# x loaded and turned ahead of w_ada, the modulation applied in place, and weight pieces of 512 columns

## What was changed

SyncE's queue waits for nothing at its start and brings the 8 tiles of x first, then w_ada. x is scaled, turned and copied raw into h; shift and scale are summed by column quarters of 512 (four row groups of the array side by side, as the later parts of w_ada were), turned by a product with a constant, and put on h in place, tile by tile; the first product with w_in waits for each tile of h. The squares go to the mask's place instead of h's. Angles and mask are worked out after h, in other places of the arena. A ring piece is now 512 rows x 512 columns (2 KB of a row in one packet instead of 1 KB), and two pieces are needed for a product over all rows; in the expert loop four pieces come free together.

```diff
-        ring = sb("ring", [P, RING, KD, PIECE])
+        ring = sb("ring", [P, RING, KQ, HALF])
...
-        mod_row = part(at_h + 6144, 2 * D)[0:1, :]
...
-        tmp = [part(at_u + i * T, T) for i in range(4)]
+        tmp = [part(at_y + i * T, T) for i in range(4)]
+        distance = part(at_u + 3 * T, T).bitcast(I32)
+        places = part(at_trig, T).bitcast(I32)
+        junk = part(at_mask, T)
...
         def columns(w, first):
-            return w[:, first:first + PIECE].rearrange("(k p) n -> p k n", p=P)
+            return [w[q * KQ * P:(q + 1) * KQ * P, first:first + HALF].rearrange("(k p) n -> p k n", p=P) for q in range(2)]
...
-        dense = [(columns(w_ada, i * PIECE), "mod_summed", i + 1) for i in range(8)]
-        ag_pieces = [columns(w_in, first) for first in (0, CH, PIECE, CH + PIECE)]
+        def pieces(w, first, count, signal, used):
+            return [(src, signal, used(i)) for i in range(count) for src in columns(w, first + i * HALF)]
+
+        dense = pieces(w_ada, 0, 4, "mod_summed", lambda i: 2 * (i + 1))
+        ag_pieces = columns(w_in, 0) + columns(w_in, CH)
         ADA2 = len(dense)
-        dense += [(columns(w_ada, (8 + i) * PIECE), "part_summed", i + 1) for i in range(16)]
+        dense += pieces(w_ada, 4 * HALF, 8, "part_summed", lambda i: i + 1)
         QK = len(dense)
-        dense += [(columns(w_in, 2 * CH + i * PIECE), "qkv_summed", min(4 * (i + 1), 24) if i < 4 else 24) for i in range(6)]
+        dense += pieces(w_in, 2 * CH, 3, "qkv_summed", lambda i: 8 * (i + 1))
         OUT = len(dense)
-        dense += [(columns(w_out, i * PIECE), "mixed", TT) for i in range(4)]
+        dense += pieces(w_out, 0, 2, "mixed", lambda i: TT)
...
-            sp.wait_ge(S["small_loaded"], 16 * 12)
+            for t in range(TT):
+                sp.dma_start(x_in[:, t, :], x[t * P:(t + 1) * P, :]).then_inc(rows_loaded[t], 16)
             for n, (src, _, _) in enumerate(dense):
-                if n < TT:
-                    sp.dma_start(x_in[:, n, :], x[n * P:(n + 1) * P, :]).then_inc(rows_loaded[n], 16)
...
-                w, first = (w_gu, (i // 2) * PIECE + (i % 2) * D) if i < 8 else (w_down, (i - 8) * PIECE)
-                return w[bass.ds(e, 1), :, first:first + PIECE].rearrange("a (k p) n -> p (a k) n", p=P)
+                w, first = (w_gu, (i // 4) * HALF + (i // 2 % 2) * D) if i < 8 else (w_down, (i - 8) // 2 * HALF)
+                at = (i % 2) * KQ * P
+                return w[bass.ds(e, 1), at:at + KQ * P, first:first + HALF].rearrange("a (k p) n -> p (a k) n", p=P)
...
-                                    sp.wait_ge(S["pair_summed"], v * FT + 2 * (i // 2 + 1))
+                                    sp.wait_ge(S["pair_summed"], v * FT + 4 * (i // 4 + 1))
...
-            act.wait_ge(S["angles_made"], 1)
-            A.activation(sin_t, tmp[1], ACT.Sin)
-            A.activation(cos_t, tmp[2], ACT.Sin).then_inc(S["sines_made"], 1)
             for t in range(TT):
                 act.wait_ge(rows_loaded[t], 16)
                 if t >= 1:
                     act.wait_ge(S["ssq_made"], t)
-                A.activation(hT[:, 0, :], x_in[:, t, :], ACT.Square, accum_out=ssq[:, t:t + 1]).then_inc(S["ssq_made"], 1)
-
-            act.wait_ge(S["scale1_made"], 1)
-            act.wait_ge(S["ssq_made"], TT)
+                A.activation(junk, x_in[:, t, :], ACT.Square, accum_out=ssq[:, t:t + 1]).then_inc(S["ssq_made"], 1)
             for n in range(0, 2 * KD, 2):
                 g, k = n // KD, n % KD
                 act.wait_ge(S["x_turned"], n + 1)
-                A.activation(hT[:, k, g * HALF:(g + 1) * HALF], half(n % 4), ACT.Identity, scale=scale1[:, k:k + 1],
-                             bias=mod1[:, k:k + 1]).then_inc(S["h_even"], 1)
+                A.copy(hT[:, k, g * HALF:(g + 1) * HALF], half(n % 4)).then_inc(S["raw_even"], 1)
+            for q in (0, 2):
+                act.wait_ge(S["mod_summed"], 2 * q + 2)
+                if q:
+                    act.wait_ge(S["mod_turned"], 1)
+                A.copy(part_sb[0], half(4 + q)).then_inc(S["even_part"], 1)
+            act.wait_ge(S["scale1_made"], 1)
+            for n in range(0, 2 * KD, 2):
+                g, k = n // KD, n % KD
+                act.wait_ge(S["raw_even"], n // 2 + 1)
+                hv = hT[:, k, g * HALF:(g + 1) * HALF]
+                A.activation(hv, hv, ACT.Identity, scale=scale1[:, k:k + 1], bias=mod1[:, k:k + 1]).then_inc(S["h_even"], 1)
+            act.wait_ge(S["angles_made"], 1)
+            A.activation(sin_t, tmp[1], ACT.Sin)
+            A.activation(cos_t, tmp[2], ACT.Sin).then_inc(S["sines_made"], 1)
             for i in range(2 * CT):
                 ct, h = i // 2, i % 2
+                if i == 4:
+                    act.wait_ge(S["zeros_made"], 1)
...
+            def take_raw(n):
+                g, k = n // KD, n % KD
+                dve.wait_ge(S["x_turned"], n + 1)
+                V.tensor_copy(hT[:, k, g * HALF:(g + 1) * HALF], half(n % 4)).then_inc(S["raw_odd"], 1)
+
+            for t in range(TT):
+                dve.wait_ge(S["rstd_made"], t + 1)
+                V.tensor_scalar(x_in[:, t, :], x_in[:, t, :], rstd[:, t:t + 1], None, ALU.mult).then_inc(S["x_scaled"], 1)
+                if t >= 4:
+                    take_raw(2 * (t - 4) + 1)
+            for n in range(9, 2 * KD, 2):
+                take_raw(n)
+            for q in (1, 3):
+                dve.wait_ge(S["mod_summed"], 2 * q + 2)
+                if q == 3:
+                    dve.wait_ge(S["mod_turned"], 2)
+                V.tensor_copy(part_sb[1], half(4 + q)).then_inc(S["odd_part"], 1)
+            dve.wait_ge(S["mod_turned"], 4)
+            link(V.tensor_tensor(mod1[:, :], bank[2][:, 0:2 * KD], cols[:, C_ADA:C_ADA + 2 * KD], ALU.add))
+            link(V.tensor_scalar(scale1[:, :], mod1[:, KD:2 * KD], 1.0, None, ALU.add))
+            V.tensor_tensor(scale1[:, :], scale1[:, :], cols[:, C_MIX:C_MIX + KD], ALU.mult).then_inc(S["scale1_made"], 1)
+            dve.wait_ge(S["scale1_made"], 1)
+            for n in range(1, 2 * KD, 2):
+                g, k = n // KD, n % KD
+                dve.wait_ge(S["raw_odd"], n // 2 + 1)
+                hv = hT[:, k, g * HALF:(g + 1) * HALF]
+                V.tensor_scalar(hv, hv, scale1[:, k:k + 1], mod1[:, k:k + 1], ALU.mult, ALU.add).then_inc(S["h_odd"], 1)
+
+            dve.wait_ge(S["x_turned"], 2 * KD)
+            link(V.tensor_copy(tmp[1], places))
...
-            for t in range(TT):
-                dve.wait_ge(S["rstd_made"], t + 1)
-                V.tensor_scalar(x_in[:, t, :], x_in[:, t, :], rstd[:, t:t + 1], None, ALU.mult).then_inc(S["x_scaled"], 1)
-            for i in range(4):
-                dve.wait_ge(S["mod_summed"], 2 * (i + 1))
-                V.tensor_copy(mod_row[:, i * HALF:(i + 1) * HALF], bank[i][0:1, :]).then_inc(S["mod_copied"], 1)
-            dve.wait_ge(S["mod_turned"], 1)
-            link(V.tensor_tensor(mod1[:, :], bank[2][:, 0:2 * KD], cols[:, C_ADA:C_ADA + 2 * KD], ALU.add))
-            link(V.tensor_scalar(scale1[:, :], mod1[:, KD:2 * KD], 1.0, None, ALU.add))
-            V.tensor_tensor(scale1[:, :], scale1[:, :], cols[:, C_MIX:C_MIX + KD], ALU.mult).then_inc(S["scale1_made"], 1)
-            dve.wait_ge(S["scale1_made"], 1)
-            dve.wait_ge(S["ssq_made"], TT)
-            for n in range(1, 2 * KD, 2):
-                g, k = n // KD, n % KD
-                dve.wait_ge(S["x_turned"], n + 1)
-                V.tensor_scalar(hT[:, k, g * HALF:(g + 1) * HALF], half(n % 4), scale1[:, k:k + 1], mod1[:, k:k + 1],
-                                ALU.mult, ALU.add).then_inc(S["h_odd"], 1)
+            dve.wait_ge(S["sines_made"], 1)
...
+            def both(n):
+
+                low, high = piece(n), piece(n + 1)
+                return lambda k, first, n=P: (high if k >= KQ else low)[:, k % KQ, first:first + n]
...
-            def mod_sums(first):
-
-                for i in range(8):
-                    w = piece(first + i)
-                    product(bank[i // 2][0:1, (i % 2) * PIECE:(i % 2 + 1) * PIECE],
-                            ((c_act[:, k:k + 1], w[:, k, :]) for k in range(KD))).then_inc(S["mod_summed"], 1)
-
-            def turn_mod():
-
-                pe.wait_ge(S["mod_copied"], 4)
-                for col in range(2 * KD):
-                    ins = M.transpose(bank[2][:, col:col + 1], mod_row[:, col * P:(col + 1) * P], ident[0:1, 0:1])
-                ins.then_inc(S["mod_turned"], 1)
+            def quarters(ps, first):
+
+                w = both(first)
+                for k in range(KD):
+                    quad = slice(32 * (k % 4), 32 * (k % 4) + 32)
+                    ins = M.matmul(ps[quad, :], c_bc[:, k, :], w(k, 0, HALF), start=k < 4, stop=k >= 4)
+                return ins
...
+            def turn_columns(source, first):
+                for i in range(4):
```

(110 more changed lines are left out.)

## The computation

```python
c_act = jax.nn.silu(c)
mod = (c_act @ w_ada + b_ada)                      # 1024 x 6144 weights
sh1, sc1, gt1, sh2, sc2, gt2 = jnp.split(mod, 6, axis=-1)
h = rms_norm(x, g_mix) * (1.0 + sc1) + sh1
a, g, q, k, v = jnp.split(h @ w_in, splits, axis=-1)
conv_out = conformer_conv(a, g, ...)               # 31 taps, depthwise, norm, silu
q, k = rotary(q, positions), rotary(k, positions)
attn_out = dilated_mixture_attention(q, k, v)
x = x + gt1 * (concat(conv_out, attn_out) @ w_out)
h2 = rms_norm(x, g_ffn) * (1.0 + sc2) + sh2
x = x + gt2 * routed_ffn(h2)                       # top 4 of 32 experts, gate, up and down
out = rms_norm(x, g_final)
```

## Where the time went without the edit

| what | us |
|---|---|
| device time, median of 3 | 2405.28 |
| profiled execution, its own time | 2403.8 |
| its span in the trace | 2402.1 |
| TensorE busy in the span | 2288.4 |
| VectorE busy in the span | 1078.4 |
| all 12 small loads landed | 10.15 |
| last of the first 8 w_ada pieces landed | 47.82 |
| x turned and made into h | 54.16 to 60.92 |
| first product with w_in | 62.29 |

### Its profile

One profiled execution on the slowest core, in us unless ns is written; L12 is line 12 of the kernel. 1 busy time (PEld: TensorE's weight loads), 2 busy tenths in 40 slices (PEclk: granted clock), 3 DMA queues, 4 the chain that ended last, 5 costly groups with the idle time before them and its releaser, 6 DMA issues.

```text
span 2402.1 us, 44668 instructions
## 1 busy us (share of the span) xinstructions
PE 2288.4 (95%) x17208; PEld 1911.8 (80%) x17209; DVE 1078.4 (45%) x2772; ACT 447.7 (19%) x906; POOL 247.0 (10%) x336
## 2 busy tenths in 40 slices
PE   6999999998976999999999999999999999999994
PEld 3444466667855898988999999999999999999993
DVE  6499327662665454544434334333333233333222
ACT  3110013550111212121111211111111111111012
POOL 3000000001000111111111111011010000000002
PEclk9999997999987999999999999999999999999997
DMA  9732000002219999999999999887887777777734
GB/s 307 235 117 76 18 1 1 1 1 73 84 57 300 338 329 319 330 317 330 315 307 312 305 304 307 268 260 233 261 257 227 223 227 228 226 213 231 231 88 155
DMA packets 467187, 505.12 MB, mean 210 GB/s; under 512 B 19384, under 2 KB 452232, under 8 KB 467112
## 3 DMA queue, kind: packets, MB, share of 16 engines
q1 hardware_dynamic: 445792, 467.69, 60.6%
q0 software_dynamic: 19200, 35.32, 6.0%
q10 hardware_dynamic: 2120, 1.04, 0.2%
HBM read 491.38 MB, written 47.19 MB: 224 GB/s over the span
## 4 chain that ended last, share of the span: by engine, by line
PE 90%; DVE 3%; SPq 3%; DMA 2%; issue 1%; POOL 1%; ACTq 0%; POOLq 0%; ACT 0%; DVEq 0%
PE bank L1201 50%; PE wide L1520 17%; PE wide L1201 10%; PE bank L1520 4%; PE wide L1486 2%; PE wide L1338 2%; PE bank L1365 1%; SPq L377 1%; PE bank L1380 1%; SPq L356 1%; PE bank L1235 1%; DVE arena L878 1%; PE bank L1463 1%; DMA ring<-in_w_ada 0%; PE bank L1397 0%
## 5 line engine op out<-in xcount | busy, mean ns | idle before, releaser
L1201 PE MATMUL bank<-arena,ring 128*128 128x128 f32 (+6 forms) x8448 | 1174.8, 301 | 2.7 <-ACT arena L711 1.8
L1201 PEld LDWEIGHTS bank<-arena,ring 128*128 128x128 f32 x8448 | 1103.2, 191 | 68.5 <-issue 67.3
L1520 PE MATMUL wide<-ring,arena 128*32 128x256 f32 (+1 forms) x3200 | 419.8, 380 | 0.0
L1520 PEld LDWEIGHTS wide<-ring,arena 128*32 128x32 f32 (+1 forms) x3200 | 331.6, 147 | 73.4 <-issue 3.0
L1159 DVE TENSOR_SCALAR arena<-bank,bias_e 128x256 f32<-128x256 f32 x256 | 123.8, 484 | 538.1 <-PE bank L1201 537.8
L728 ACT ACTIVATE arena<-arena 128x256 f32<-128x256 f32 x256 | 106.6, 416 | 1240.0 <-DVE arena L1159 1240.0
L1120 DVE SCALAR_TENSOR_TENSOR arena<-wide,here,arena 128x512 f32<-128x512 f32 (+3 forms) x91 | 58.7, 645 | 363.0 <-PE wide L1520 362.6
L522 POOL TENSOR_TENSOR settled<-minus_half 1x1 f32<-1x1 f32 x99 | 18.4, 186 | 1387.5 <-DVE arena L1120 858.0
L818 DVE SCALAR_TENSOR_TENSOR arena<-arena,conv_cols 128x1024 f32<-128x1024 f32 x120 | 154.2, 1285 | 4.3
L711 ACT ACTIVATE arena<-wide,ada,scale 128x256 f32<-128x256 f32 x264 | 126.9, 560 | 128.2 <-PE wide L1486 128.2
L1161 DVE TENSOR_SCALAR arena<-bank,bias_e 128x256 f32<-128x256 f32 x256 | 121.8, 476 | 0.0
(11 more groups left out here) (275 smaller groups left out, 1451.0 us busy)
## 6 DMA issues: line engine op xcount, KB each, us to landing
ring<-in_w_gu SPq DMA_DIRECT2D x256, 1024.0 KB, 7.8
ring<-in_w_down SPq DMA_DIRECT2D x128, 1024.0 KB, 7.5
ring<-in_w_ada SPq DMA_DIRECT2D x24, 1024.0 KB, 11.1
ring<-in_w_in SPq DMA_DIRECT2D x10, 1024.0 KB, 8.2
arena<-in_x SPq DMA_DIRECT2D x16, 512.0 KB, 4.9
ring<-in_w_out SPq DMA_DIRECT2D x4, 1024.0 KB, 5.3
xn_rows<-arena SPq DMA_DIRECT2D x8, 512.0 KB, 2.6
sum_rows<-arena SPq DMA_DIRECT2D x8, 512.0 KB, 2.8
```

What stands on the lines that cost most here:

```text
L1201: ins = M.matmul(ps, w, m, start=i == 0, stop=i == len(pairs) - 1)
L1520: ins = M.matmul(ps[bank_q][at:at + m, col:col + PIECE], actT[:, k, token:token + m], w[:, k, :], start=k == 0, stop=k == FT - 1)
```

## A guess before measuring

The way to the first projection product at 62.29 us was taken to bound the kernel. 2405.3 us less 8 to 9, from a product at 54 us with the expert loop at zero, gave 2397 us, range 2387 to 2406.

## Timing with the edit

About level: a run takes 0.14% less time than it did.

| | kernel before | changed kernel |
|---|---|---|
| device time, median of 20 runs each | 2406.54 us | 2403.91 us |
| lowest to highest | 2403.89 to 2409.60 | 2399.84 to 2404.95 |
| profiled execution, its own time | 2403.8 | 2403.73 |
| its span | 2402.1 | 2401.9 |

The ratio is 0.9986, interval 0.998 to 0.9992: 2.6 us or 0.14% less by the medians, where 8 to 9 were forecast. That is clear of noise, but lies within 0.2%, which the forecast had given a chance of 0.20. The profiled execution of the kernel before is quicker than all 20 runs of the table, so the two spans differ by 0.2 us only, and the traces show where time went within that pair, not where the 2.6 us are won.

A forecast was written before the change was run, and what follows sets the result against it.

The forecast's parts named there:

- The start of the first product carries through to the end: First product with w_in, at 62.29 us: TensorE works nearly without a gap afterwards, so a shift passes through to the end.
- The last needed w_ada piece lands near 42 us, and the bound from it is 48: Front: last w_ada piece near 42 us instead of 47.82; a 1.86 us quarter and about 4 us more bound the product.
- The second path: Front: squares, GpSimd's 13 us for eight tiles, scaling and turning leave raw h about 22 us after the small loads, at 40.
- The small loads end at 18 us instead of 10: Front: many short packets sharing the engines with x were guessed to end at 18 us instead of 10.
- Four quarters in 11 us, then 3 to the product: Front, after raw h at 40: four quarters with turns 11 us, copy to first tile 3; product at 54, 8 us earlier.
- The clock: TensorE's granted clock in the front and first products: the prediction gave it no term.
- Angles and mask hide beside the first products: After h: about 26 us of VectorE work falls beside TensorE's first two products, which take as long.
- The expert loop moves by zero: Expert loop, TensorE busy 399.16 of 400 us: change put at zero, with 1 us or so for waits in weights' order.
- The way to the other side: Small loads lasting to 30 us, expert loop losing 0.1 us a visit: product at 66, 2413 us; slower had chance 0.10.
- the 8.3 us forecast for the front: Front: first product with w_in at 54 us instead of 62.29, put as 8 us earlier.

## Afterwards

### Why the gain was 2.6 us and not 8 to 9

The main cause: the first product with w_in starts at 62.29 us in both kernels, because the early loads of x and w_ada hold up the 12 small loads (c, biases, taps, positions, router), behind which each engine's order puts the rest of the front, even the work on x that needs none of them. The small loads landed at 10.15 us before and at 27.5 after. With the single wait that keeps x behind them put back, the changed kernel took 2395.2 us; with the squares and scalings of x put ahead of everything that needs a small load, 2396.0; with the router's 1024 short packets loaded later, 2396.3. Each is 7.6 to 8.8 us less than the changed kernel's 2403.9 by the medians; their 95% intervals end at 2399.6 to 2400.5 us, below it.

The forecast, step by step:

- *The start of the first product carries through to the end.* Right. With the work on x put first it started 8.1 us earlier, at 54.18, and the kernel took 7.9 us less than the changed one. It is not a rule for every part: with the new pieces of weights alone the product started 2.4 us later than before, and the kernel took 4.1 us less.
- *The last needed w_ada piece lands near 42 us, and the bound from it is 48.* It did not bind: no quarter (the sum over 512 columns of shift or scale) waited for a weight in the changed kernel, whose queue had moved all 12.6 MB of x and w_ada by 39 us. With the small loads early it was on the path; then the last quarter waited until 47.8, and the product came at 56.56, 8.9 us behind the landing where the bound had 6, since the quarter and the last turns took 7.2 us at a granted clock of 0.50 instead of 3.7.
- *The second path: raw h (x turned, without shift and scale) about 22 us after the small loads.* Right as a sum, 27.5 to 49.4, but partly by luck: squares and GpSimd's part for eight tiles took 11.6 us (31.05 to 42.66) where 13 were put, and the scaling and turning behind them 6.7 where some 5.5 were left.
- *The small loads end at 18 us instead of 10.* This is the step that failed. Its mechanism was right, its size was not: 27.5. From 10 to 20 us the two queues got nearly the same number of packets (468 against 458, then 671 against 681), and half of the 2120 small packets carry 128 bytes of the router's weights. The guess had no row behind it; the count of packets in the profile of before pointed to a later end: 132 small packets for each of 16 engines, each now behind a packet of 4 or 2 KB. In the changed kernel's trace a small and a large packet together took an engine 0.13 to 0.18 us (busy share over packets, 10 to 20 us), so an estimate from this is 17 to 24 us for 132 such pairs. It is no exact law: with the router's packets, half of all, loaded later, the rest still landed at 21.3 us. The Trainium skill's "DMA: Bandwidth & Descriptors", section "Queues, rings and completion order", states that an engine takes turns between the queues it has work for and drains one packet, there a bundle of typically 9 to 17 descriptors, before it switches. The nearly equal counts from 10 to 20 us agree with turns; 197 against 459 from 5 to 10 us are not equal, and how long one turn is the counts cannot show.
- *Four quarters in 11 us, then 3 to the product.* Right for the quarters, 49.49 to 60.69; the rest took 1.6 us, about half of what was put. With 27.5 in place of 18 the forecast's own sum gives 63.5 us for the start.
- *The clock.* Not in the sum, though it cost 1.7 us: TensorE was busy 3.47 of the first 40 us instead of 22.41, and the first pair of products took 15.67 us instead of 13.97 at a granted clock of 0.89. With products that nothing reads put into TensorE's idle time and between the quarters, the pair took 13.97 us at 1.00; the kernel took 2402.8 us, which the runs can't tell from 2403.9.
- *Angles and mask hide beside the first products.* Right: VectorE worked on them from 64.99 to 91.5 us, while TensorE's chain has no wait from 62.29 to 203 us, and the product that needs the whole convolution came without one at 293.03.
- *The expert loop moves by zero.* Right for the full part, 399.27 of 400 us busy against 399.16. At its start the changed kernel's trace regains the 2.0 us that it was behind: the second gather no longer holds TensorE for 1.8 us, since weights come at 387 GB/s instead of 350.
- *The way to the other side*, small loads that last to 30 us and 0.1 us lost at each visit of the expert loop, came near in its first cause. But its product at 66 us counted a landing 2.5 us later than the measured one and 3 us for the last step, and the loop lost nothing.

So the 8.3 us forecast for the front did not come, and 1.7 went to the clock. The 2.6 us that were measured most likely belong to the new pieces of weights: alone, with the old front, they gave a ratio of 0.9985, that of the whole change (0.9986). Which stage wins them stays open: with the expert loop back in the old pieces the kernel still took 2404.4 us, and the one trace of the kernel before is of an execution some 2.7 us quicker than its median, so it doesn't show what the usual run loses.

### What to carry to other kernels

Before large loads are moved to the start, count the packets, and not only the bytes, of the small loads beside them, and ask what stands behind those in each engine's order; a wait that looks like idle time of a queue may be what keeps the critical loads short. When the front is rebuilt, put the work that needs only the early data ahead of the work that needs the late. And price the clock: here TensorE, idle for most of the front, began its first long stage 1.7 us slower.

### What the runs showed of the hardware

- Packets of 2 KB came at 387 GB/s, those of 1 KB at 348 to 350, in the same stretch (the first expert's weights) of kernels with the one or the other. The Trainium skill's "DMA: Bandwidth & Descriptors", section "Where 436 GB/s comes from", gives about 358 GB/s as a core's limit at the memory, half of what a pair of cores shares. Here one core ran, and its measured 387 is above that figure, so the measurement decides.
- A low granted clock shows up as a factor on short work too: one quarter's 16 instructions took 1.92 us at 1.00, and 3.64 us in a stretch with a granted clock of 0.50.
- Executions of one kernel differ with the mean granted clock. With the work on x put first, the seven runs went from 2391.8 us at 0.978 to 2399.6 at 0.974 (and 2399.9 at 0.975); with the new pieces alone, the ten went from 2401.0 at 0.978 to 2405.9 at 0.974. The trace of a single execution can thus be some microseconds off the median.
- ScalarE's issue of the last small load took 9.53 us in the changed kernel and 0.60 before, with the same 12 loads on its queue; its next work could not begin before 16.4 us.
- GpSimd's two operations per tile of x took 0.19 to 0.75 and 0.55 to 0.95 us in the changed kernel; before, they took 0.22 to 1.19 and 0.97 to 1.54 us. What slows them was not tried.
